# Product-key lookups on one core: diagonals and part of the weighted sum moved to VectorE, landing waits on every fourth gather, dots in place

## The chip, the cores and the metric

The kernel runs on one core of a Trainium2 chip. The metric is the device time of one execution in microseconds (us). TensorE, VectorE, ScalarE, GpSimd and SyncE are called PE, DVE, ACT, POOL and SP here, as in the profile; PEld is the weight load of PE.

## What is computed

256 tokens of 1024 numbers pass through two transformer blocks. The first (convolution, windowed attention, mixture of experts) and the attention and Hyena part of the second lie ahead of everything that is changed. The change is in the last stage, a product-key lookup (`peer`). For each token and each of 8 heads, the 16 best of 128 x 128 keys are found; each pick names one row of a table `u` and the same row of a table `v`, both 16384 x 1024:

```python
def chunk(xc):                                   # 128 tokens
    q = (xc @ wq).reshape(128, 8, 2, half)
    s1 = jnp.einsum('chd,hnd->chn', q[:, :, 0], keys1)
    s2 = jnp.einsum('chd,hnd->chn', q[:, :, 1], keys2)
    v1, i1 = lax.top_k(s1, 16)
    v2, i2 = lax.top_k(s2, 16)
    ...                                          # 256 sums of pairs, and their indices
    best, pos = lax.top_k(cand, 16)
    eidx = jnp.take_along_axis(cidx, pos, axis=-1)
    g = jax.nn.softmax(best, axis=-1)
    a = jnp.einsum('chkd,cd->chk', u_tab[eidx], xc)
    wgt = jax.nn.gelu(a) * g
    return jnp.einsum('chk,chkd->cd', wgt, v_tab[eidx])
```

The result is scaled, added to the residual and normalized. All of it is in f32.

## The kernel before

Tokens lie on the 128 partitions, in two tiles of 128 (t = 0, 1). A tile has 8 x 16 = 128 picks for each token, so it needs 128 gathers from `u` and 128 from `v`. One gather is an indirect DMA of POOL (line 1200): it fetches, for each of the 128 partitions, the table row that `rowid` names there, 128 x 1024 f32, 512 KB. The stage has 512 of them.

**Turns.** The gathers go in 16 turns of 32 rows (`GROUP`), in the order `TURNS`: u0 u1 v0 u2 v1 u3 v2 u4 v3 u5 v4 u6 v5 u7 v6 v7. Turn j covers two heads of tile j // 4. In this text v2[29] is row 29 of turn v2, and a **pair** is 64 gathers, from the first of one v turn to the first of the next.

**Buffers.** There are 28 row buffers of 128 x 1024 (`ROWBUFS`), parts of older tiles; so a row can appear as `ring`, `tok`, `dft` or `idft` in the profile. Each gather takes the buffer that was used longest ago, which in the steady state is the one of the 28th gather before it, and POOL waits until that row has been read (`row_reader`): a u row is read when DVE has taken its dot (`dotted`), a v row when PE has summed it (`summed`) or DVE has added it (`added`). POOL also waits until an earlier gather has landed (`awaited`): the 6th before for the first 64, then the 10th before. POOL issues in order; whatever one gather waits for, all later ones wait for too.

**What happens to a row.** For a u row, `dots_of(j)` on DVE multiplies it with the tokens (in PSUM) and sums along the row (line 2248); the product itself goes to a scratch tile with two slots, `dotjunk`. After 32 dots ACT takes the gelu and `weigh(j)` (DVE) makes the 32 weights. For a v row, `diagonals(j)` on ACT (line 1504) makes a 128 x 128 diagonal matrix of its weights, and `sum_rows(j)` on PE (line 1043) multiplies that matrix with the row, in two halves of 512 columns, and accumulates in PSUM over four turns. In the trace a row of `sum_rows` has 4 weight loads and 4 matmuls. Diagonal i of a turn takes the place of diagonal i of the turn before, so ACT waits until PE has used that one (`summed`). `on_vector(j, i)` names the v rows that DVE adds itself instead (`add_rows`, lines 2281 and around), by one multiply-add into the scratch tile each: the odd rows of v6, and those of v7 but for its last four.

**The order on DVE** is written out by hand (last lines of the listing). For j = 1 to 7: the dots of turn j, then (at j = 5) `into_residual(0)`, which adds the first tile's sum to the residual, (at j = 7) `final_norm(0)`, then `weigh(j)`, then `picks_of(j + 2)`, a chain of some 55 small dependent instructions (MAX8, FIND_INDEX8, MATCH_REPLACE8, from line 2173) that finds the picks for the turn after next and writes their row numbers. Behind the loop come `add_rows(6)`, `add_rows(7)`, `into_residual(1)` and `final_norm(1)`. ACT and PE go through their parts in the same order of turns.

## Time and profile before

| | us |
|---|---|
| median of 3 runs | 1712.99 |
| lowest, highest | 1709.55, 1715.34 |
| the profiled execution | 1716.07 |
| its span in the profile | 1714.3 |
| first gather of the stage | 938.57 |
| last gather of the stage issued | 1691.94 |

The span goes from the first to the last recorded instruction. The lookup stage is the last 45% of it. In that stage the profile is best read by turns: the names `in_peer_u_dram` and `in_peer_v_dram` on POOL's gathers tell which table a row is from, so each change of the name is the start of a turn. v2 starts at 1238.3, u4 at 1278.1, v3 at 1329.0. "remote" and "issue" as the releaser of a wait mean that no recorded instruction ended it. A release put down to an engine that had long been done is not that engine's. The rows that matter are shown in a section of their own below.

### The profile page before, as it was taken

What the parts mean: (1) busy time and instruction counts of PE and PEld (TensorE: products, weight loads), DVE (VectorE), ACT (ScalarE), POOL (GpSimd) and SP (SyncE); (2) the same over time, 40 slices, a digit from 0 to 9 for tenths busy, and PEclk for the clock granted to TensorE, in tenths of its full rate; (3) what the DMA queues carried; (4) which work ended last, traced back from release to release, by engine and by line L of the source; (5) the groups of instructions that cost most, each with busy time, mean ns of one, the idle gap of its engine ahead of it and who ended that gap; (6) DMA issues with size and microseconds to landing.
All of it is one profiled execution on the core that took longest, in us unless ns stands there. A gap on an engine that the chain in (4) does not pass through costs nothing.

```text
span 1714.3 us, 17923 instructions
## 1 busy us (share of the span) xinstructions
PE 1445.6 (84%) x6094; PEld 803.3 (47%) x6094; DVE 925.7 (54%) x2037; ACT 319.2 (19%) x644; POOL 501.7 (29%) x541
## 2 busy tenths in 40 slices
PE   8999989999999999999999865767677685867466
PEld 6878454343434343488877753222223232323122
DVE  5979753232323222555454978492929384744744
ACT  3133231010100111301062103121102020211001
POOL 3000000000000000000000556576666757575763
PEclk9999989999999999999999977787878787888888
DMA  9776959999999999843240978999999989999996
GB/s 312 275 272 216 340 240 429 423 428 429 429 428 428 429 428 428 309 151 144 98 136 17 379 294 318 353 393 362 366 399 337 410 324 409 335 395 338 391 368 233
DMA packets 135357, 565.39 MB, mean 330 GB/s; under 512 B 11513, under 2 KB 17446, under 8 KB 122748
## 3 DMA queue, kind: packets, MB, share of 16 engines
q1 hardware_dynamic: 60668, 295.66, 43.3%
q0 software_dynamic: 74416, 268.84, 41.1%
q8 instruction: 32, 0.52, 0.1%
q14 instruction: 33, 0.27, 0.0%
q10 hardware_dynamic: 208, 0.09, 0.0%
HBM read 563.49 MB, written 1.06 MB: 329 GB/s over the span
## 4 chain that ended last, share of the span: by engine, by line
PE 67%; DVE 12%; issue 11%; DMA 5%; ACT 2%; POOL 1%; another core or an unknown queue 1%; ACTq 0%; DVEq 0%; POOLq 0%; SPq 0%
PE psum L414 47%; PE psum L1043 18%; DVE arena L1656 3%; DVE scratch L2248 2%; DVE arena L1710 2%; DMA ring<-in_peer_v_dram,attnT 2%; DMA ring<-in_peer_u_dram,attnT 2%; POOL ring L1200 1%; DMA ring<-in_ada_w_dram 1%; ACT arena L1504 1%; PE psum L897 0%; PE psum L767 0%; PE psum L773 0%; DMA tok<-in_peer_v_dram,attnT 0%
## 5 line engine op out<-in xcount | busy, mean ns | idle before, releaser
L1043 PE MATMUL psum<-ring,arena 128*128 128x512 f32 x772 | 386.9, 650 | 185.2 <-issue 93.4
L1043 PEld LDWEIGHTS psum<-ring,arena 128*128 128x128 f32 x772 | 157.2, 206 | 411.5 <-issue 346.7
L414 PE MATMUL psum<-ring,arena 128*64 128x512 f32 (+1 forms) x1552 | 340.4, 594 | 1.4 <-DVE arena L1936 1.4
L2248 DVE CUSTOM_DVE_ANT_0 scratch<-ring,psum 128x1024 f32<-128x1024 f32 x216 | 255.1, 1218 | 61.9 <-DMA ring<-in_peer_u_dram,attnT 52.3
L414 PE MATMUL psum<-actT,ring 128*128 128x256 f32 (+1 forms) x1424 | 270.2, 350 | 20.7 <-issue 18.5
L1200 POOL DMA_INDIRECT dft<-in_peer_u_dram,attnT x10 | 9.5, 948 | 927.5 <-DVE attnT L2218 923.5
L414 PEld LDWEIGHTS psum<-actT,ring 128*128 128x128 f32 x1424 | 239.6, 198 | 51.0 <-issue 28.2
L1200 POOL DMA_INDIRECT ring<-in_peer_u_dram,attnT x216 | 204.8, 948 | 166.2 <-issue 60.2
L1200 POOL DMA_INDIRECT ring<-in_peer_v_dram,attnT x218 | 208.9, 958 | 72.7 <-issue 60.9
L414 PEld LDWEIGHTS psum<-ring,arena 128*64 128x64 f32 (+1 forms) x1552 | 109.1, 137 | 217.3 <-issue 203.9
L1504 ACT ACTIVATE arena<-ident,attnT 128x128 f32<-128x128 f32 x226 | 81.2, 396 | 424.5 <-PE psum L1043 184.3
L1978 DVE TENSOR_TENSOR arena<-arena,psum 128x512 f32<-128x512 f32 x16 | 16.9, 1058 | 203.9 <-PE psum L414 203.9
L414 PEld LDWEIGHTS psum<-arena,scratch 128*128 128x128 f32 x544 | 63.4, 192 | 13.0 <-issue 13.0
L414 PE MATMUL psum<-arena,scratch 128*128 128x128 f32 x544 | 67.8, 278 | 0.0
L414 PE MATMUL psum<-tok,arena 128*128 128x512 f32 x128 | 59.2, 605 | 0.0
L414 PE MATMUL psum<-ring,tok 128*128 128x512 f32 x128 | 55.8, 594 | 0.6 <-DVE tok L1791 0.6
L2173 DVE MAX8 qT<-arena 128x8 f32<-128x128 f32 x64 | 16.8, 288 | 64.3 <-remote 44.2
L2002 DVE TENSOR_TENSOR resid<-resid,psum 128x512 f32<-128x512 f32 x64 | 44.0, 688 | 13.8 <-PE psum L414 13.8
L2281 DVE SCALAR_TENSOR_TENSOR scratch<-ring,attnT,scratch 128x1024 f32<-128x1024 f32 x24 | 30.8, 1284 | 36.9 <-DMA ring<-in_peer_v_dram,attnT 35.6
L1996 DVE COPY tok<-psum 128x512 f32<-128x512 f32 x16 | 11.1, 692 | 72.9 <-PE psum L414 72.9
L1656 DVE SCALAR_TENSOR_TENSOR arena<-arena,colsB 128x256 f32<-128x256 f32 x120 | 47.8, 480 | 0.1
L1397 ACT ACTIVATE arena<-psum 128x512 f32<-128x512 f32 x16 | 9.6, 597 | 182.8 <-PE psum L414 182.8
(410 smaller groups left out, 1389.8 us busy)
## 6 DMA issues: line engine op xcount, KB each, us to landing
ring<-in_w_gate_dram SPq DMA_DIRECT2D x32, 2048.0 KB, 11.7
ring<-in_w_up_dram SPq DMA_DIRECT2D x32, 2048.0 KB, 15.6
ring<-in_w_down_dram SPq DMA_DIRECT2D x32, 2048.0 KB, 14.5
ring<-in_w_in_dram SPq DMA_DIRECT2D x15, 2048.0 KB, 12.7
ring<-in_ada_w_dram SPq DMA_DIRECT2D x12, 2048.0 KB, 15.0
ring<-in_w_out_dram SPq DMA_DIRECT2D x4, 2048.0 KB, 7.9
ring<-in_peer_wq_dram SPq DMA_DIRECT2D x4, 2048.0 KB, 15.3
ring<-in_w_attn_out_dram SPq DMA_DIRECT2D x2, 2048.0 KB, 7.7
```

The source lines that it names most:

```text
L414: return nc.tensor.matmul(o, lhsT, rhs, start=(k == 0), stop=(k == n - 1))
L1043: last = nc.tensor.matmul(psum[:, 4 + 2 * t + n, :], diag[:, i, :], rowbufs[b][:, n * 512:(n + 1) * 512], start=first, stop=final)
L1200: pool.indirect_dma_start(out=rowbufs[b], out_offset=None, in_=tab, in_offset=bass.IndirectOffsetOnAxis(ap=rowid[:, j // 4, k:k + 1], axis ...
L1504: nc.scalar.activation(diag[:, i, :], ident[:, :], ACT.Identity, scale=gates[:, j // 4, k:k + 1]).then_inc(ev("diag_ready"), 1)
L1656: V.scalar_tensor_tensor(yT[:, c, :], vpad[:, c, j:j + T], w, yT[:, c, :], ALU.mult, ALU.add).then_inc(ev("tap"), 1)
L1710: v(V.scalar_tensor_tensor(acc, w, scT[:, k, 0:1], acc, ALU.mult, ALU.add), "ada_summed" if done else None)
L1978: V.tensor_tensor(hperm, silu.rearrange("p (q k) -> p q k", k=4), psum[0:BOTH, 4, :].rearrange("p (q k) -> p q k", k=4), ALU.mult).then_in ...
L1996: V.tensor_copy(yrow[:, 512:1024], psum[0:BOTH, 6, :]).then_inc(ev("y_ready1"), 1)
L2002: V.tensor_tensor(r, r, psum[:, MIX_BANK[n, t], :], ALU.add).then_inc(ev("mixed"), 1)
L2173: step(V.max(vals[:, 8 * r:8 * r + 8], src))
L2248: V.tensor_tensor_reduce(dotjunk[:, i % junk, :], rowbufs[b], x, 1.0, 0.0, ALU.mult, ALU.add, dots[:, t, k:k + 1]).then_inc(ev("dotted"), 1)
L2281: V.scalar_tensor_tensor(acc, rowbufs[b], w, acc, ALU.mult, ALU.add).then_inc(ev("added"), 1)
```

## The change

It has five parts, all in the lookup stage.

1. `awaited` returns a row only for every fourth gather (n % 4 == 0); the other gathers have no landing wait.
2. The diagonals of turns 0 to 6 are made by DVE, in blocks of 8 (`MADE`), one TENSOR_TENSOR of 128 x 8 x 128 each: the identity times the weights, both repeated by their access pattern. Block q of turn j is written in `dots_of(j + 1)`, behind dot 8q + 7, and waits for PE's sum of row 8q + 7 of turn j - 1. PE waits for `diag_ready` once for a block. ACT makes the diagonals of turn 7 alone.
3. `on_vector` is true also for rows 1, 5, 9, ... 29 of v0 to v5. These 48 rows are added by DVE; PE and the diagonals' use leave them out, so PE sums 24 rows in such a turn. `add_rows(j - 1)` now stands in DVE's loop, at the end of pass j, behind `weigh(j)` and `picks_of(j + 2)`.
4. The dot writes its product over the row itself, in the row's buffer; `dotjunk` and the wait for the dot before it are gone.
5. `into_residual(0)` now also scales what DVE has added and adds it to the residual, two operations of 128 x 1024 more.

```diff
         finaljunk = actT[:, :, :].rearrange("p c t -> p (c t)").rearrange("p (a d) -> p a d", d=D)
-        dotjunk = scratch
         diag = arena2[:, :].rearrange("p (i c) -> p i c", c=P)
...
             m = n - (6 if n < 64 else 10)
-            return None if m < 0 else row_place(*TURNS[m // GROUP], m % GROUP)
+            return None if m < 0 or n % 4 else row_place(*TURNS[m // GROUP], m % GROUP)
 
         def on_vector(j, i):
-            return i % 2 == 1 and (j == LAST - 1 or (j == LAST and i < GROUP - 4))
+            if j < LAST - 1:
+                return i % 4 == 1
+            return i % 2 == 1 and (j == LAST - 1 or i < GROUP - 4)
 
         picks_on = {eng: list(itertools.accumulate([0] + [int(on_vector(j, i) == (eng == "vector")) for j in range(LAST + 1) for i in range(GROUP)]))
                     for eng in ("vector", "tensor")}
...
+
+        def diagonal_blocks(j):
+            return range(GROUP // MADE) if j < LAST else ()
...
                     b, use = row_place("v", j, i)
                     pe.wait_ge(ev(f"row_in{b}"), 16 * use)
-                    pe.wait_ge(ev("diag_ready"), sums_to(j, i))
+                    if j == LAST:
+                        pe.wait_ge(ev("diag_ready"), GROUP // MADE * LAST + sums_to(j, i) - sums_to(LAST - 1, GROUP - 1))
+                    elif i % MADE == 0:
+                        pe.wait_ge(ev("diag_ready"), GROUP // MADE * j + i // MADE + 1)
...
                         continue
-                    if j:
-                        act.wait_ge(ev("summed"), sums_to(j - 1, i))
+                    act.wait_ge(ev("summed"), sums_to(j - 1, i))
...
                         gate_exp(j + 1)
-                diagonals(j)
+                if j == LAST:
+                    diagonals(j)
...
-            def dots_of(j, picks=range(GROUP), junk=2):
+            def diagonals_made(j, q):
+
+                t, i0 = j // 4, MADE * q
+                k = GROUP * (j % 4) + i0
+                if j:
+                    dve.wait_ge(ev("summed"), sums_to(j - 1, i0 + MADE - 1))
+                elif q == 0:
+                    full(dve, f"ks{NT - 1}3")
+                V.tensor_tensor(diag[:, i0:i0 + MADE, :], rep_(ident[:, :], 1, [P, MADE, P]), rep_(gates[:, t, k:k + MADE], 2, [P, MADE, P]),
+                                ALU.mult).then_inc(ev("diag_ready"), 1)
+
+            def dots_of(j, picks=range(GROUP)):
 
                 t = j // 4
                 x = psum[:, 2 * t:2 * t + 2, :].rearrange("p b c -> p (b c)")
-                    V.tensor_tensor_reduce(dotjunk[:, i % junk, :], rowbufs[b], x, 1.0, 0.0, ALU.mult, ALU.add,
+                    V.tensor_tensor_reduce(rowbufs[b], rowbufs[b], x, 1.0, 0.0, ALU.mult, ALU.add,
                                            dots[:, t, k:k + 1]).then_inc(ev("dotted"), 1)
-                    if i or junk == 1:
-                        dve.wait_ge(ev("dotted"), GROUP * j + i + 2 - junk)
-                dve.wait_ge(ev("dotted"), GROUP * j + picks[-1] + 1)
+                    if j and i % MADE == MADE - 1 and i // MADE in diagonal_blocks(j - 1):
+                        diagonals_made(j - 1, i // MADE)
                 if picks[-1] < GROUP - 1:
                     return
+                dve.wait_ge(ev("dotted"), GROUP * j + picks[-1] + 1)
                 v(V.tensor_copy(stat("dummy", 1), epscol[:, 0:1]), "dots_ready")
 
             def weigh(j):
...
-                    if j == LAST - 1 and i == 1:
+                    if j % 4 == 0 and i == 1:
                         V.tensor_scalar(acc, rowbufs[b], w, None, ALU.mult).then_inc(ev("added"), 1)
                     else:
...
-                if t == 1:
-                    v(V.tensor_tensor(o, o, g2row, ALU.mult))
-                    v(V.tensor_tensor(r, r, o, ALU.add))
+                v(V.tensor_tensor(o, o, g2row, ALU.mult))
+                v(V.tensor_tensor(r, r, o, ALU.add))
                 dve.wait_ge(ev("summed"), sums_to(4 * t + 3, GROUP - 1))
                 for n in range(2):
...
-            dots_of(0, range(0, 4), 1)
+            dots_of(0, range(0, 4))
...
-            add_rows(LAST - 1)
+                add_rows(j - 1)
             add_rows(LAST)
             into_residual(1)
             final_norm(1)
```

Three places show what stands in a row on an engine. **POOL**, where v2's turn ends (its rows 26 to 31) and u4's begins; `row_in` waits are for landings, `dotted`, `summed` and `added` for the reader of the buffer. Before:

```order
245 L1200 DMA ring<-in_peer_v_dram,attnT 128x1024 [waits row_in22,dotted]
246 L1200 DMA ring<-in_peer_v_dram,attnT 128x1024 [waits row_in23,dotted]
247 L1200 DMA ring<-in_peer_v_dram,attnT 128x1024 [waits row_in6,summed]
248 L1200 DMA ring<-in_peer_v_dram,attnT 128x1024 [waits row_in7,summed]
249 L1200 DMA ring<-in_peer_v_dram,attnT 128x1024 [waits row_in8,summed]
250 L1200 DMA ring<-in_peer_v_dram,attnT 128x1024 [waits row_in9,summed]
251 L1200 DMA ring<-in_peer_u_dram,attnT 128x1024 [waits row_in12,summed,rowid_ready]
252 L1200 DMA ring<-in_peer_u_dram,attnT 128x1024 [waits row_in13,summed]
```

After:

```order
176 L1208 DMA ring<-in_peer_v_dram,attnT 128x1024 [waits dotted] x3
177 L1208 DMA ring<-in_peer_v_dram,attnT 128x1024 [waits row_in6,summed]
178 L1208 DMA ring<-in_peer_v_dram,attnT 128x1024 [waits added]
179 L1208 DMA ring<-in_peer_v_dram,attnT 128x1024 [waits summed] x2
180 L1208 DMA ring<-in_peer_u_dram,attnT 128x1024 [waits row_in12,summed,rowid_ready]
181 L1208 DMA ring<-in_peer_u_dram,attnT 128x1024 [waits added]
182 L1208 DMA tok<-in_peer_u_dram,attnT 128x1024 [waits summed] x2
```

The landing waits stand on every fourth row now, and v2[29] waits for `added`: that is DVE's addition of v2[1], whose buffer it takes. The same wait stands on row 29 of each of the turns v0 to v5.

**DVE**, from the last two dots of turn 3 to the beginning of `picks_of(5)`. Before:

```order
881 L2248 ISA scratch,attnT<-ring,psum 128x1024 [waits row_in25,dotted]
882 L2248 ISA attnT 128x1
883 L2255 COPY st<-epscol 128x1 [waits dotted]
884 L2261 TENSOR_REDUCE st<-attnT 128x2 [waits best_exp,dots_ready]
885 L2262 RECIPROCAL st<-st 128x2 [waits dve_step]
886 L2263 TENSOR_TENSOR attnT<-attnT,st 128x32 [waits dve_step]
887 L2266 TENSOR_TENSOR attnT<-attnT 128x32 [waits gelu_done,dve_step]
888 L2173 MAX qT<-arena 128x8 [waits bank_read6,weights_ready]
```

After (L2253 is the block of diagonals):

```order
906 L2267 ISA ring,attnT<-ring,psum 128x1024 [waits row_in24]
907 L2267 ISA attnT 128x1
908 L2267 ISA ring,attnT<-ring,psum 128x1024 [waits row_in25]
909 L2267 ISA attnT 128x1
910 L2253 TENSOR_TENSOR arena<-ident,attnT 128x1024 [waits summed]
911 L2274 COPY st<-epscol 128x1 [waits dotted]
912 L2280 TENSOR_REDUCE st<-attnT 128x2 [waits best_exp,dots_ready]
913 L2281 RECIPROCAL st<-st 128x2 [waits dve_step]
914 L2282 TENSOR_TENSOR attnT<-attnT,st 128x32 [waits dve_step]
915 L2285 TENSOR_TENSOR attnT<-attnT 128x32 [waits gelu_done,dve_step]
916 L2181 MAX qT<-arena 128x8 [waits bank_read6,weights_ready]
```

The fourth block of v2's diagonals stands between the last dot and `weigh(3)`; the wait of each dot for an earlier dot is gone.

**DVE**, where `picks_of(5)` ends and the dots of turn 4 begin. Before:

```order
911 L2217 SCALAR_TENSOR_TENSOR attnT<-vtok 128x32 [waits dve_step]
912 L2218 CAST attnT<-attnT 128x32 [waits dve_step]
913 L2235 TENSOR_TENSOR attnT<-kdup 128x32 [waits rowid_ready]
914 L2248 ISA scratch,attnT<-ring,psum 128x1024 [waits bank_full3,row_in18,bank_full2,best_shift]
915 L2248 ISA attnT 128x1
916 L2248 ISA scratch,attnT<-ring,psum 128x1024 [waits row_in19]
```

After (L2300 is a line of `add_rows(2)`, with v2[1] in the first of its rows):

```order
939 L2225 SCALAR_TENSOR_TENSOR attnT<-vtok 128x32 [waits dve_step]
940 L2226 CAST attnT<-attnT 128x32 [waits dve_step]
941 L2243 TENSOR_TENSOR attnT<-kdup 128x32 [waits rowid_ready]
942 L2300 SCALAR_TENSOR_TENSOR scratch<-ring,attnT,scratch 128x1024 [waits row_in27,best_shift]
943 L2300 SCALAR_TENSOR_TENSOR scratch<-ring,attnT,scratch 128x1024 [waits row_in19,added]
944 L2300 SCALAR_TENSOR_TENSOR scratch<-idft,attnT,scratch 128x1024 [waits row_in1,added]
945 L2300 SCALAR_TENSOR_TENSOR scratch<-ring,attnT,scratch 128x1024 [waits row_in5,added]
946 L2300 SCALAR_TENSOR_TENSOR scratch<-ring,attnT,scratch 128x1024 [waits row_in23,added]
947 L2300 SCALAR_TENSOR_TENSOR scratch<-ring,attnT,scratch 128x1024 [waits row_in9,added]
948 L2300 SCALAR_TENSOR_TENSOR scratch<-ring,attnT,scratch 128x1024 [waits row_in15,added]
949 L2300 SCALAR_TENSOR_TENSOR scratch<-ring,attnT,scratch 128x1024 [waits row_in27,added]
950 L2267 ISA ring,attnT<-ring,psum 128x1024 [waits bank_full3,row_in18,bank_full2,added]
```

The eight additions of v2's rows have come in between the search and the next turn's dots.

## Rows read from the trace of the kernel before

**Rows 1.** The page: busy times, then busy tenths in 40 slices of 42.9 us.

```profile
PE 1445.6 (84%) x6094; PEld 803.3 (47%) x6094; DVE 925.7 (54%) x2037; ACT 319.2 (19%) x644; POOL 501.7 (29%) x541
...
DVE  5979753232323222555454978492929384744744
...
DMA  9776959999999999843240978999999989999996
```

**Rows 2.** Windows by pair: stretch us, length, busy us (instructions), PE clock, DMA share, GB/s.

```profile
1054.30:1146.40 92.10, 63.91 (x128) 26.64 (x128) 62.59 (x150) 20.39 (x50) 60.29 (x65) 0.80 0.97 376
...
1238.30:1329.00 90.70, 63.08 (x128) 26.30 (x128) 55.22 (x132) 14.49 (x36) 60.32 (x64) 0.80 0.96 370
...
1511.30:1603.20 91.90, 62.39 (x128) 26.17 (x128) 41.51 (x73) 12.64 (x28) 60.15 (x64) 0.82 0.97 370
1603.20:1691.90 88.70, 59.68 (x105) 21.34 (x106) 44.48 (x45) 8.72 (x21) 63.26 (x63) 0.81 0.99 381
```

**Rows 3.** Timeline of POOL, the stage's first rows: start, length, operation, idle before.

```profile
939.91 0.97 POOL L1200 DMA_INDIRECT idft<-in_peer_u_dram,attnT  x1 [0.30 <-issue]
941.19 0.94 POOL L1200 DMA_INDIRECT ring<-in_peer_u_dram,attnT  x1 [0.30 <-issue]
```

**Rows 4.** Timeline of POOL where v2's turn ends and u4's begins.

```profile
1278.13 0.95 POOL L1200 DMA_INDIRECT ring<-in_peer_u_dram,attnT  x1 [0.30 <-issue]
1285.77 0.94 POOL L1200 DMA_INDIRECT ring<-in_peer_u_dram,attnT  x1 [6.69 <-remote]
```

**Rows 5.** Waits, 940 to 1714 us: us in total, times, longest.

```profile
POOL ring L1200 <- remote: 40.3, 13, 7.4
...
POOL ring L1200 <- PE psum L1043: 29.8, 24, 3.4
...
POOL ring L1200 <- DMA ring<-in_peer_u_dram,attnT: 8.0, 15, 1.4
```

**Rows 6.** Windows of DVE inside `picks_of(5)`.

```profile
1247.40:1268.30 20.90, 3.26 (x16) 0.92 1.03 410
1268.30:1285.50 17.20, 3.01 (x11) 0.59 0.97 388
1285.50:1295.10 9.60, 8.49 (x28) 0.85 0.71 218
```

**Rows 7.** Timeline of DVE, last dot of turn 3 and first search of `picks_of(5)`.

```profile
1243.42 1.22 DVE L2248 CUSTOM_DVE_ANT_0 scratch<-ring,psum 128x1024 f32<-128x1024 f32 x1
...
1245.82 0.49 DVE L2173 MAX8 qT<-arena 128x8 f32<-128x128 f32 x2
```

**Rows 8.** Windows of all engines, in v2's turn and in v5's.

```profile
core 0: us, PE busy (x) PEld busy (x) DVE busy (x) ACT busy (x) POOL busy (x), PEclk, DMA share, GB/s
1268.30:1279.20 10.90, 3.84 (x5) 1.05 (x4) 1.40 (x7) 0.40 (x1) 8.34 (x9) 0.64 1.02 409
1541.50:1552.00 10.50, 2.77 (x5) 0.94 (x4) 0.00 (x0) 0.40 (x1) 8.06 (x9) 0.80 1.03 410
```

**Rows 9.** Groups by line, 940 to 1714 us: busy us, mean ns, idle before.

```profile
L1504 ACT ACTIVATE arena<-ident,attnT 128x128 f32<-128x128 f32 x226 | 81.2, 396 | 424.5 <-PE psum L1043 184.3 <-remote 125.5 <-issue 105.1
...
L2248 DVE CUSTOM_DVE_ANT_0 scratch<-ring,psum 128x1024 f32<-128x1024 f32 x216 | 255.1, 1218 | 61.9 <-DMA ring<-in_peer_u_dram,attnT 52.3 <-issue 3.5 <-remote 1.6
L2281 DVE SCALAR_TENSOR_TENSOR scratch<-ring,attnT,scratch 128x1024 f32<-128x1024 f32 x24 | 30.8, 1284 | 36.9 <-DMA ring<-in_peer_v_dram,attnT 35.6 <-issue 1.3
```

**Rows 10.** Timeline of all engines at the last gather.

```profile
1691.17 0.19 PEld L1043 LDWEIGHTS psum<-ring,arena 128*128 128x128 f32 x1 [0.43 <-issue]
1691.59 0.19 PEld L1043 LDWEIGHTS psum<-ring,arena 128*128 128x128 f32 x1 [0.23 <-issue]
1691.94 0.94 POOL L1200 DMA_INDIRECT ring<-in_peer_v_dram,attnT  x1 [0.30 <-issue]
...
1693.29 1.23 DVE L2289 TENSOR_TENSOR scratch<-scratch,arena 128x1024 f32<-128x1024 f32 x1
```

**Rows 11.** Windows of v6's turn and of v3's.

```profile
1603.20:1645.30 42.10, 27.64 (x53) 9.83 (x54) 23.94 (x29) 2.24 (x6) 32.34 (x33) 0.89 1.02 404
1329.00:1368.90 39.90, 25.50 (x52) 10.62 (x52) 12.61 (x46) 3.75 (x8) 30.12 (x33) 0.80 1.03 409
```

More of the change, by code:

```diff
@@ L42 @@
 LAST = 7
+MADE = 8
 EPS = 1e-6
@@ L2310, in _ @@
             mix_in(1, 0)
-            dots_of(0, range(0, 4), 1)
+            dots_of(0, range(0, 4))
             mix_in(1, 1)
-            dots_of(0, range(4, 5), 1)
+            dots_of(0, range(4, 5))
             pn_rows(1)
-            dots_of(0, range(5, 8), 1)
+            dots_of(0, range(5, 8))
             half_out("pn", 1, modsc[:, 2, :], mod[:, 24:32, 0])
```

## The prediction

> **What bounds the kernel now.** I read the page first: PE is busy 84% and DVE 54% of the span, but from slice 23 on the DMA row stands at 7 to 9 and DVE's mostly at 2 to 9 by turns: there the transfers are the busiest [rows 1]. So the stage of 512 gathered rows, 938.6 to 1714.3 us, is a stage of its own. I cut it into pairs of turns by the time at which POOL issues the first gather of a v turn. A pair has 64 rows and takes 90.7 to 92.1 us, with the DMA engines busy 96 to 97% of it, ACT 9 to 20 us, DVE 42 to 63 us, POOL 60 us [rows 2]. The pace of the stage is POOL's: a gather takes 0.94 us and the next comes 0.30 us behind, 1.245 us a row, and it does so at the stage's very first rows too, when nothing is awaited [rows 3]. 64 rows at that pace are 79.7 us. **A pair loses 11 to 12 us**, and the timeline of POOL has them in two pieces: a hole of 6.7 us behind the first u row that follows a v turn (1278.13, then 1285.77; such a hole stands in every pair, in the sums as "remote", 40.3 us in 13), and up to 3.4 us each at some rows that wait for PE's sums, 29.8 us in 24 [rows 4, 5].
>
> Why the hole? The rows ahead of it tell. While POOL still issues at pace, in v2's turn, the other engines starve. DVE's search for the top 16 (`picks_of`) should be a dense chain; its first 11 instructions are. Then in 20.9 us it starts 16 instructions, 3.26 us of work, in the next 17.2 us 11, and in the 9.6 us from 1285.5 on 28 instructions with 8.49 us of work [rows 6, 7]. The release is the same moment at which POOL's hole ends, 7.4 us after POOL's last gather. From 1268.3 on PE has the same illness: 5 matmuls in 10.9 us, with its data there. In v5's turn, where DVE has nothing to do at all, PE starts 5 in 10.5 us too [rows 8]. So PE is not fed faster when DVE asks for nothing: each engine gets its instructions slowly as long as the DMA engines are full (share 1.03), and all recover when the gathers drain. POOL's own hole is the last of these.
>
> The Trainium skill, "Runtime: NRT & Kernel Launch", section on instruction fetch, lets an engine's instruction memory be refilled in large blocks, ahead of need; by that a chain of small instructions would not be held up, and the forecast below would fall to the first rival. This trace speaks against it with 16 starts in 20.9 us, without saying why.
>
> **The change part by part.**
>
> *Every fourth landing wait alone.* POOL has one instruction less on three rows of four. The waits never ended anything of size: those on u transfers are 8.0 us in 15 [rows 5], a good part of it the usual 0.30 us a row, and rows without them run at the same 1.245 us [rows 3]. Between 0 and, if the 0.30 us were all instruction, 0.3 x 48 = 14 us a pair; the first rows exclude that, so 0.
>
> *Diagonals by DVE.* Of ACT's 226 small activations at 396 ns [rows 9] 206 go. They stood beside other work (ACT itself waits 184 us for PE on this line, [rows 9]); nothing gained on the path. DVE gets 28 blocks 128x1024. The nearest row is 1.23 us [rows 10]; four a turn are 4.9 us, between dots that follow each other at 1.15 us while rows arrive at 1.245 us. DVE falls behind by 4 us and ends u's dots about 1.2 us later than now (only the last block stands behind the last landed row). Each waits for the PE sum of the turn before, 8 rows at once; PE with 24 rows instead of 32 is at most as late as now.
>
> *Dots in place.* One wait less a dot; the dot keeps its 1.22 us [rows 9]. Nothing on the path, fewer instructions for DVE (a third of a turn's).
>
> *Every fourth v row added by DVE.* PE loses 48 rows of 4 records; with 0.43 us from one weight load to the next [rows 10] that is 1.72 us a row, 8 rows a turn, 13.8 us. This ends the waits for PE's sums, about 4 us a pair (29.8 us in all, [rows 5]). DVE adds 8 x 1.28 = 10.3 us [rows 9], in time it has. `into_residual(0)` grows by two operations of 1.22 us [rows 10] in a turn with room.
>
> *The new wait.* Here is the point. Of 28 buffers, the gather v[29] takes the one of v[1] of its own turn. Now that wait is for PE's sum of v[1]; after the change it is for DVE's add of v[1] (order fence on POOL). DVE comes to it only behind the turn's last dots, `weigh`, and the whole of `picks_of` (order fences on DVE). Behind v[29] on POOL's queue stand all later gathers.
>
> The clock of one turn, from v[0]'s issue: u's last dot ends at +6.3 us now (the last dot starts at 1243.42 and takes 1.22, against 1238.3, [rows 2, 7]), +7.5 with the block, `weigh` 1.2 us more, picks start at +8.8. v[28] is issued at 28 x 1.245 = +34.9, and v[29] is due at +36.1.
> - Fed at full speed, picks take about 16 us (1.6 us, then 6.3 us of work in 38.1 us, then 8.5, [rows 6, 7]): end +25, add +26. No stall, 10 us to spare.
> - Starved as now, they don't come through in time. Starving lasts until the gathers drain: v[28] is the last, so +34.9 + 7.4 = +42.3. In those 33.5 us DVE does 33.5 x 27 / 38.1 = 24 instructions where it now did 27, so 31 of the 55 are left, 10.6 us at 28 in 9.6; other turns had up to 13 us left by the same count, and I take 11.5. Picks end at +53.8, the add at +55.1. **v[29] stalls 55.1 - 36.1 = 19 us**, 18 to 21.
>
> In that case the old hole has no more reason (the drain has happened just before), nor have the waits for PE: the pair costs 79.7 + 19 = 98.7 us, against 91.4 now: +7.3, and with the range +6.5 to +9.5. I take +8, since six or so further rows get small waits when DVE works off 8 adds and late dots. The hang-up meets the five turns v0 to v4, the ones with picks behind their dots: 5 x 8 = +40. The pair from v5 on has no picks, its add of row 1 is done by +10, PE's waits are gone: between -12 (no hole) and 0; I take -4, the waits. The last pair and the tail keep their shape: 16 adds there as now; from the last gather (1691.94) to the end 22.4 us [rows 10]. **Sum: +36 us.**
>
> What speaks against DVE beside POOL: the Trainium skill ("SBUF — State Buffer", section Who interferes with whom) says that a DVE instruction with two inputs in SBUF holds up a GpSimd one that reads SBUF. In v6's turn, where DVE adds 16 rows, POOL needs 32.3 us for 33 gathers against 30.1 in v3's turn [rows 11]: 0.14 us for each add. For 8 adds and 4 blocks that is at most 1.7 us a pair, and in the sum it would be 10 us in all; inside a stall it is hidden.
>
> **The rivals.**
> - *A, DVE is fed (faster).* DVE has a third fewer instructions in the dots, POOL and ACT far fewer. If the shortage comes after so many instructions and now falls behind the picks, nothing stalls at v[29]. The holes of POOL then come more rarely, since it has 1.25 instructions a row instead of 2: if one of 7.3 us comes every 102 rows (64 x 2 / 1.25), a pair is 79.7 + 4.6 = 84.3, 7.1 less; x 6 = -43, 1670 us. For it: PE and POOL start to starve later than DVE, each after a number of instructions of its own. Against it: DVE starves from the picks' start on, and the add, block and dots of a turn are still about 80 instructions.
> - *B, DVE is fed half better (no change).* It decides from where the picks end: before v start +35 there is no stall. With 1.4 times the supply 34 instructions come in the starved time, 21 are left, 7.2 us, the stall is 14.7 and the pair 94; x 5 = +13, less 4 for v5 and up to 10 in the last pair: 1713 to 1722.
> - *C, worse (slower still).* Without the small waits that now let the engines catch up, DVE starves already in the dots; v rows then wait for dots too, one more hole of 7 us in some pairs: 5 x 5 us on top, 1775.
> - *D, POOL hindered alone:* up to +10 us with A's gain halved; falls in the range.
> - *That it doesn't do what it says:* the order shows that it does.
>
> **How the numbers follow.** The profiled run took 1716.07 us (span 1714.3), the median of the runs is 1712.99, 3.1 lower. +36 gives 1752 by the first and 1749 by the second; I predict 1749. Chances: forecast 0.48, C 0.09, B 0.13 (of which 0.10 within 0.3%, 5 us, which is about what a measurement of this kernel can tell), A with D 0.30. So slower 0.60, same 0.10, faster 0.30. The forecast's own range is 1738 to 1764 (5 x 6.5 - 8 and 5 x 9.5 + 3). To leave out at most 0.2 the range must reach to A's middle, where some of the hole stays: 1676 to 1770.
>
> **What would show it.** In the changed kernel's trace: a hole of 18 to 21 us in POOL before the gather of v[29] in turns v0 to v4, released by DVE's line 2300; none of 7 us behind the first u row; hardly a wait of POOL for PE; picks with some 27 us of idle time; pairs of 98 to 100 us but for v5's at 84 to 88; PE behind the landings by less than now; DMA share of a pair below 0.92. If DVE's picks end within 17 us of their start and the pairs are at 84, A is right and my reading of what starves DVE was wrong. A stall at v[29] of under 12 us would make it B.

## The result: 1776.9 us, 3.75% slower, and the profile after

| | before | after |
|---|---|---|
| median of 8 runs, us | 1713.22 | 1776.90 |
| lowest to highest | 1708.84 to 1716.89 | 1774.45 to 1780.82 |
| ratio, 95% interval | | 1.0375 (1.0359 to 1.0391) |
| span of the profiled run, us | 1714.3 | 1774.0 |

The changed kernel is 64 us slower. The forecast was slower by 36 us, 1749, with a range up to 1770: the direction and the wait that makes the loss were right, the size was not, and the time lies above the range. The page after, with the rows that answer to [rows 1]:

```profile
PE 1367.6 (77%) x5902; PEld 769.0 (43%) x5902; DVE 1012.6 (57%) x2115; ACT 244.4 (14%) x436; POOL 523.4 (30%) x541
...
DVE  4978752222222323555538986938659295773764
...
DMA  9776969999999999543407887995959789599997
```

Where the DMA row had mostly 8 and 9 from slice 23 on, it now drops to 5 in one slice of every few: in five of the pairs the transfers stop once. POOL's 541 instructions are the same, but busy 21.7 us longer. The pairs, as in [rows 2], with the v turn of the same number first (stretch, length, busy us of PE, PEld, DVE, ACT, POOL with counts, PE clock, DMA share, GB/s):

```profile
1055.90:1157.00 101.10, 49.91 (x96) 20.71 (x96) 80.35 (x168) 3.02 (x4) 63.01 (x64) 0.74 0.87 340
1157.00:1261.60 104.60, 49.85 (x96) 20.40 (x96) 68.52 (x146) 3.02 (x4) 62.49 (x64) 0.71 0.82 322
1261.60:1365.70 104.10, 49.77 (x96) 20.59 (x96) 68.23 (x146) 3.02 (x4) 63.00 (x64) 0.73 0.82 323
1365.70:1471.70 106.00, 50.60 (x96) 20.74 (x96) 69.36 (x148) 3.02 (x4) 63.54 (x64) 0.71 0.82 321
1471.70:1574.40 102.70, 48.98 (x96) 20.04 (x96) 72.85 (x152) 3.02 (x4) 63.44 (x64) 0.73 0.83 326
1574.40:1664.30 89.90, 50.68 (x96) 20.35 (x96) 52.08 (x80) 6.54 (x12) 63.73 (x65) 0.73 0.96 370
1664.30:1756.15 91.85, 62.35 (x118) 23.19 (x119) 47.73 (x50) 9.36 (x22) 66.89 (x64) 0.83 0.96 370
```

The five pairs with a search of picks take 518.5 us, where five at the 91.4 us that the prediction set against them took 457; the one without it takes 89.9. What ends POOL's waits (us in all, times, longest) answers to [rows 5]:

```profile
POOL ring L1208 <- DVE scratch L2300: 44.8, 2, 22.9
...
POOL ring L1208 <- DVE scratch L2298: 38.9, 2, 20.1
...
POOL idft L1208 <- DVE scratch L2300: 23.2, 1, 23.2
POOL ring L1208 <- remote: 14.5, 7, 4.7
```

Five waits, 106.9 us, end with DVE's add (lines 2298 and 2300). POOL's waits for PE's sums (line 1051, `ring`) are down from 29.8 us to 0.9 us in 3. One of the five in POOL's timeline, where [rows 4] were read before: v2[28] and v2[29].

```profile
1297.01 0.95 POOL L1208 DMA_INDIRECT ring<-in_peer_v_dram,attnT  x1 [0.31 <-issue]
1319.83 1.86 POOL L1208 DMA_INDIRECT ring<-in_peer_v_dram,attnT  x1 [21.87 <-DVE scratch L2300]
1321.99 1.02 POOL L1208 DMA_INDIRECT ring<-in_peer_v_dram,attnT  x1 [0.30 <-issue]
```

And DVE in the same turn, in its timeline (last block of diagonals, `weigh`, first search, end of the picks, first two adds) and in windows as in [rows 6]:

```profile
1271.02 1.23 DVE L2253 TENSOR_TENSOR arena<-ident,attnT 128x1024 f32<-128x1024 f32 x1 [1.31 <-issue]
1280.15 0.15 DVE L2274 COPY st<-epscol 128x1 f32<-128x1 f32 x1 [7.90 <-remote]
...
1289.26 0.49 DVE L2181 MAX8 qT<-arena 128x8 f32<-128x128 f32 x2 [1.21 <-issue]
...
1318.04 0.19 DVE L2243 TENSOR_TENSOR attnT<-kdup 128x32 f32<-128x32 f32 x1
1318.27 2.61 DVE L2300 SCALAR_TENSOR_TENSOR scratch<-ring,attnT,scratch 128x1024 f32<-128x1024 f32 x2
```

```profile
1269.70:1289.20 19.50, 2.13 (x7) 0.93 1.03 409
1289.20:1306.00 16.80, 3.24 (x16) 0.71 0.83 333
1306.00:1318.20 12.20, 11.73 (x48) 0.83 0.00 1
```

The starving that the prediction read in [rows 6] is there again and begins earlier: between 1269.7 and 1289.2 DVE starts 7 instructions, in the next 16.8 us 16 of the search's, and the other 48 in the 12.2 us from 1306.0 on, 9.0 us behind POOL's last gather. In those 12.2 us no gather is in flight (DMA share 0.00).

### The profile page after: what moved, and what is told of

Read it like the earlier page. It is cut to its first block, busy times and chain, and to the rows that moved or that the text cites. A ratio compares the mean times of both kernels' runs of the same rounds, so it can differ in the third digit from the quotient of the medians.

```text
span 1774.0 us, 16662 instructions
## 1 busy us (share of the span) xinstructions
PE 1367.6 (77%) x5902; PEld 769.0 (43%) x5902; DVE 1012.6 (57%) x2115; ACT 244.4 (14%) x436; POOL 523.4 (30%) x541
## 4 chain that ended last, share of the span: by engine, by line
PE 53%; DVE 18%; issue 11%; POOL 10%; DMA 5%; another core or an unknown queue 1%; ACT 1%; SPq 0%; DVEq 0%; POOLq 0%; ACTq 0%
PE psum L419 44%; POOL ring L1208 8%; PE psum L1051 8%; DVE ring L2267 6%; DVE arena L1664 3%; DMA ring<-in_peer_v_dram,attnT 2%; DVE arena L1718 2%; DMA ring<-in_peer_u_dram,attnT 1%; DMA ring<-in_ada_w_dram 1%; DVE arena L2253 1%; POOL tok L1208 1%; DMA ring<-in_w_in_dram 1%; DVE tok L2267 1%; POOL idft L1208 0%
## 5 line engine op out<-in xcount | busy, mean ns | idle before, releaser
L1051 PE MATMUL psum<-ring,arena 128*128 128x512 f32 x608 | 319.2, 673 | 300.1 <-DMA ring<-in_peer_v_dram,attnT 233.3
L1051 PEld LDWEIGHTS psum<-ring,arena 128*128 128x128 f32 x608 | 127.7, 215 | 489.0 <-issue 296.5
L2267 DVE CUSTOM_DVE_ANT_0 ring<-ring,psum 128x1024 f32<-128x1024 f32 x216 | 252.8, 1217 | 25.1 <-DMA ring<-in_peer_u_dram,attnT 18.6
L1208 POOL DMA_INDIRECT ring<-in_peer_v_dram,attnT x218 | 219.7, 1008 | 154.7 <-issue 61.3
L419 PEld LDWEIGHTS psum<-actT,ring 128*128 128x128 f32 x1424 | 239.6, 198 | 48.1 <-issue 22.9
L1208 POOL DMA_INDIRECT ring<-in_peer_u_dram,attnT x216 | 212.2, 983 | 106.8 <-issue 61.6
L2300 DVE SCALAR_TENSOR_TENSOR scratch<-ring,attnT,scratch 128x1024 f32<-128x1024 f32 x64 | 82.2, 1285 | 49.2 <-DMA ring<-in_peer_v_dram,attnT 37.7
L1051 PE MATMUL psum<-dft,arena 128*128 128x512 f32 x40 | 22.5, 677 | 47.7 <-DMA dft<-in_peer_v_dram,attnT 39.8
L1944 DVE TENSOR_TENSOR arena<-psum,xgain 128x1024 f32<-128x1024 f32 x17 | 20.8, 1225 | 37.0 <-PE psum L419 37.0
## 6 DMA issues: line engine op xcount, KB each, us to landing
ring<-in_w_down_dram SPq DMA_DIRECT2D x32, 2048.0 KB, 14.5
ring<-in_ada_w_dram SPq DMA_DIRECT2D x12, 2048.0 KB, 14.9
ring<-in_peer_wq_dram SPq DMA_DIRECT2D x4, 2048.0 KB, 11.3
```

What stands on the lines that cost most here:

```text
L419: return nc.tensor.matmul(o, lhsT, rhs, start=(k == 0), stop=(k == n - 1))
L1051: last = nc.tensor.matmul(psum[:, 4 + 2 * t + n, :], diag[:, i, :], rowbufs[b][:, n * 512:(n + 1) * 512], start=first, stop=final)
L1208: pool.indirect_dma_start(out=rowbufs[b], out_offset=None, in_=tab, in_offset=bass.IndirectOffsetOnAxis(ap=rowid[:, j // 4, k:k + 1], axis ...
L1944: V.tensor_tensor(xT, psum[:, 0:2, :].rearrange("p b (k c) -> p (b k) c", k=4), rep_(xgain[:, :], 2, [P, KD, BOTH]), ALU.mult).then_inc(ev ...
L2267: V.tensor_tensor_reduce(rowbufs[b], rowbufs[b], x, 1.0, 0.0, ALU.mult, ALU.add, dots[:, t, k:k + 1]).then_inc(ev("dotted"), 1)
L2300: V.scalar_tensor_tensor(acc, rowbufs[b], w, acc, ALU.mult, ALU.add).then_inc(ev("added"), 1)
```

## The experiments

Pair means the one that begins with v2. Hole is the longest stop of POOL in a pair and the row that it stands before (for v[29] and u[5] the mean of five), the usual 0.30 us between gathers included. The ratio is to the kernel before as it ran beside the run: medians 1711.8 for e1 to e4, 1714.0 for e5 to e8, 1712.1 for e9 to e12, 1717.8 for e13 to e16.

| run | edit | us | ratio to before (95%) | pair, us | hole, us |
|---|---|---|---|---|---|
| after | all parts | 1776.9 | 1.0375 (1.0359 to 1.0391) | 104.1 | 21.4 at v[29] |
| e1_no_vector | part 3 undone | 1709.9 | 0.9992 (0.9976 to 1.0007) | 90.4 | 4 to 8 at u[1] |
| e2_two_adds_first | 2 adds before the picks | 1760.8 | 1.0301 (1.0270 to 1.0332) | 101.1 | 11.3 at u[5] |
| e3_late_rows | DVE adds rows 15 to 29 | 1712.8 | 0.9997 (0.9978 to 1.0017) | 91.6 | 3 to 7 at u[1] |
| e4_waits_only | before with part 1 | 1710.9 | 0.9997 (0.9978 to 1.0016) | 91.0 | 6 to 8 at u[1] |
| e5_ten_extra | before, 10 more gathers | 1729.8 | one run | 90.9 | 6 to 8 at u[1] |
| e6_half_rows_before | before, half the bytes | 1714.7 | one run | 90.9 | 3 to 4 at u[1], again at u[2] |
| e7_half_rows_after | after, half the bytes | 1778.4 | one run | 104.0 | 21.7 at v[29] |
| e8_act_diagonals | part 2 undone | 1781.5 | 1.0381 (1.0351 to 1.0411) | 103.8 | 23 at v[29] |
| e9_pause_after | after, 4 pauses a pair | 1761.0 | 1.0283 (1.0258 to 1.0308) | 98.0 | none at v[29] |
| e10_pause2_after | longer pauses | 1793.3 | 1.0461 (1.0415 to 1.0506) | 101.9 | none at v[29] |
| e11_pause_before | before, 4 pauses a pair | 1750.6 | 1.0220 (1.0194 to 1.0247) | 96.0 | none |
| e12_throttle | before, 4 in flight | 1819.9 | 1.0619 (1.0586 to 1.0651) | 104.8 | none |
| e13_rare_pause_after | after, 2 short pauses | 1773.8 | 1.0333 (1.0293 to 1.0372) | 102.7 | 18.3 at v[29] |
| e14_rare_pause_before | before, 2 short pauses | 1720.8 | 1.0021 (1.0003 to 1.0039) | 92.0 | 3 to 5 at u[0] |
| e15_short_pause_before | shorter ones | 1719.1 | 1.0009 (0.9993 to 1.0025) | 91.4 | 3 to 6 at u[0] to u[2] |
| e16_rare_pause_no_vector | e1 with e14's pauses | 1717.2 | 1.0005 (0.9989 to 1.0021) | 92.9 | 3 to 4 at u[0] |

**Which part costs.** e1 takes DVE's adds of v0 to v5 out, and with them part 5, and leaves the rest of the change. The edit without its lines on part 5:

```diff
         def on_vector(j, i):
-            if j < LAST - 1:
-                return i % 4 == 1
-            return i % 2 == 1 and (j == LAST - 1 or i < GROUP - 4)
+            return i % 2 == 1 and (j == LAST - 1 or (j == LAST and i < GROUP - 4))
```

> The changed kernel without its part 3 (and 5): PE sums all rows of v0 to v5 again, DVE adds none of them; diagonals by DVE, dots in place and fewer landing waits stay. My theory (the new wait of v[29] for DVE's add behind a starved picks chain makes the loss): no hole at v[29]; 5 x 21 us of holes gone, PE's waits and perhaps a hole of 7 us behind the first u row back; 1690 to 1715 us. Rival 1 (DVE's blocks of diagonals or the dots in place slow POOL or the landings): a pair still takes 98 us or more, 1750 us or more.

Met: 1709.9. Part 3 makes the whole loss, and the other parts together make no difference that can be measured. The waits of POOL are of the kinds of before again, the hole ("remote", 40.3 us before) and PE's sums (line 1049; 29.8 us before):

```profile
POOL ring L1206 <- remote: 41.1, 13, 7.6
...
POOL ring L1206 <- PE psum L1049: 18.8, 22, 2.6
```

e4 puts part 1 alone on the kernel before (`return None if m < 0 or n % 4 else row_place(...)`).

> The kernel before with part 1 alone: landing waits on every fourth gather. My theory: waits never bound, so within 0.3% of before (1708 to 1718 us), unless POOL's hole behind the first u row goes because POOL has fewer instructions: then 6 x 4 to 7 us less, 1673 to 1690 us.

1710.9, no difference, as the likelier half said; the hole stays, so it doesn't hang on how many instructions POOL has.

**Is it the order of adds and picks?** e2 puts two adds ahead of the search (`add_rows` is given bounds for it, not shown):

```diff
+                split = 6 if j + 2 <= LAST else 0
+                add_rows(j - 1, 0, split)
                 if j + 2 <= LAST:
                     picks_of(j + 2)
-                add_rows(j - 1)
+                add_rows(j - 1, split, GROUP)
```

> The changed kernel with the adds of rows 1 and 5 of each v turn ahead of the search of picks; the other six stay behind it. The next buffer that waits for the search is then that of v[9], taken by u[5], 8 rows or 10 us later. If DVE stays starved until the gathers drain (my theory), the hole moves to u[5] and shrinks by what the search gets done in 10 more starved us (7 instructions, some 3 to 6 us): hole 15 to 20 us, 1745 to 1770 us. Rival (the shortage ends by itself after some 37 us): the hole shrinks by 10 us, 1727 us.

The time, 1760.8, is in my range. The hole at v[29] is gone and stands at u[5], where I put it: five waits for DVE's add of v[9], 45.7 us in 4 and 10.9 in 1, so 11.3 each and not 15 to 20; stops of 3 to 6 us at u[3] and u[4] stand before it. e3 gives DVE the rows 15, 17, ... 29:

```diff
             if j < LAST - 1:
-                return i % 4 == 1
+                return i % 2 == 1 and 15 <= i < 30
```

> The changed kernel with other rows for DVE: 15, 17, ... 29 of v0 to v5, still 8 a turn, behind the search. The first buffer that waits for them is taken by u[11], at v start + 53.5 us instead of 36.1. My theory: a hole before u[11] of about 12 us (starved until then, then the search's rest), none at v[29]; 1735 to 1750 us. Rival (picks come through in time without the drain): no hole, 1675 to 1700 us.

Neither. No hole is at v[29], and u[11] waits for DVE's add in four turns, but only 2.1 us. The time is that of before: the old hole at u[1] is back (waits on "remote" 38.7 us in 11), DVE recovers in it, and its search ends at about the time at which u[11] is due. So the loss needs both: the adds behind the search, and an early row among them. POOL's waits for PE fell from 29.8 [rows 5] to 9.7 us, but its gathers became longer, 1.00 us in the mean against 0.95.

e8 undoes part 2, so ACT makes all diagonals (`diagonal_blocks` empty, ACT's and PE's waits as before).

> The changed kernel with its part 2 undone: ACT makes all diagonals, one for each row that PE sums; DVE no blocks. If the blocks delay the picks and hold up POOL (two inputs in SBUF), a gather goes back from 0.99 to 0.97 us or below and the hole at v[29] from 21 to 19 us: 1755 to 1768 us. If they cost nothing: 1774 to 1780 us.

The gathers did become shorter, a mean of 0.967 us against 0.994 in the changed kernel (0.952 before, all 512). But the holes grew to 21.0 to 24.2 us (18.5 to 22.9 in the changed kernel, both without the usual 0.30), and the time did not fall: 1781.5, next to the second branch. Over the five pairs 64 rows without the hole take 81.3 us and the hole 22.6, against 82.6 and 21.1: what POOL gains it waits longer at v[29]. In the time of the whole, diagonals on DVE neither cost nor bring anything here.

**What starves the engines?** e6 and e7 fetch only 512 numbers a partition from v0 on, with the same instructions; e7 also writes the dot's product into the scratch tile and waits for each dot. The rows are then other pieces of the tables, and the other half of each buffer is stale, so the sums are not the reference's.

```diff
-                    pool.indirect_dma_start(out=rowbufs[b], out_offset=None, in_=tab,
+                    pool.indirect_dma_start(out=rowbufs[b] if turn < 2 else rowbufs[b][:, 0:D // 2], out_offset=None,
+                                            in_=tab if turn < 2 else tab.rearrange("e (h d) -> (e h) d", h=2),
```

> The kernel before, in which each gather from turn v0 on fetches 512 numbers a partition and not 1024 (pieces of other rows; half the sums' data are stale). Instructions and their counts are the same, the DMA engines are half empty. My theory (engines starve because the DMA engines are full): picks_of(5) is dense, 16 us from start to end; PE's weight loads come at full pace; POOL's hole shrinks to about the 2 to 4 us of a landing. 1650 to 1685 us. Rival (each engine slows down after so many instructions, whatever the transfers do): the same idle times in the picks and on PE.

> The changed kernel with the same half gathers from v0 on, and with the dot's product in the scratch tile from turn 1 on, each dot waited for (that holds the kept half of a buffer finite). My theory: picks dense, done at v start + 27, no hole before v[29], about the time of the kernel before with half gathers or below: 1650 to 1685 us. Rival (the add comes too late by DVE's work alone): holes of 10 us or more at v[29], 1700 us or more.

My theory fell with both. In e6 the windows of DVE in `picks_of(5)` and of all engines, at the places of [rows 6, 8]:

```profile
1247.40:1268.30 20.90, 3.34 (x16) 0.95 0.72 210
1268.30:1284.00 15.70, 2.93 (x10) 0.66 0.66 195
```

```profile
1268.30:1279.20 10.90, 3.20 (x4) 1.05 (x4) 1.31 (x6) 0.40 (x1) 8.21 (x9) 0.73 0.71 210
```

16 instructions in 20.9 us as before, PE 4 matmuls in 10.9 us where it had 5, with 210 GB/s and not 410, and a DMA share of 0.7; the gathers' queue moved 45744 packets in all and not 74416. In e7 the five holes at v[29] are 44.2 (2), 40.7 (2) and 23.8 us, the time 1778.4. **Full DMA engines are not what starves the others.** The stop at u[1] is halved in e6, but a second one of the same length follows at u[2]. POOL's pace, too, is its own: 1.25 us a row with half the bytes.

e5 puts ten gathers ahead of the first, landed before it.

```diff
+                    if turn == 0 and i == 0:
+                        for x in range(10):
+                            bx = row_of[x][0]
...
+                            pool.indirect_dma_start(out=rowbufs[bx], out_offset=None, in_=tab,
+                                                    in_offset=bass.IndirectOffsetOnAxis(ap=rowid[:, 0, x:x + 1], axis=0)).then_inc(
+                                                        ev("bcast_in"), 16)
+                        pool.wait_ge(ev("bcast_in"), 16 * (7 + 10))
```

> The kernel before with 10 more gathers ahead of the first (into the first ten buffers, landed before the first real one), some 20 us more in all. It asks what sets POOL's hole of 7 us behind the first u row, which stands at gathers 97, 161, 225, ... of the stage, 64 apart, with 2 instructions a row as with 1.25. If it comes after every 64 gathers (a ring of descriptors that must drain), it moves 10 gathers forward, to row 23 of the v turns. If it hangs on the turn's place in the program (table change, instruction supply, my reading), it stays at u[1].

The hole stays at u[1], the second branch. POOL's last v gather of the turn is at 1292.89, so u4[0] is at 1294.13, and the stop stands before u4[1], as in [rows 4]:

```profile
1294.13 0.94 POOL L1209 DMA_INDIRECT ring<-in_peer_u_dram,attnT  x1 [0.30 <-issue]
1302.09 0.95 POOL L1209 DMA_INDIRECT ring<-in_peer_u_dram,attnT  x1 [7.02 <-remote]
```

So it does not come at a fixed number of gathers: with the ten extra ones in the count, all six holes come 10 later. That leaves the turn's place in the program. The distance from POOL's last pause, by which the next expectations go, is no rule: the five holes behind the first stand 43 to 48 gathers behind the last gap of 3.2 us or more in the kernel before, but 50 to 64 in e1.

**What the hole waits for, and the others.** The order fence names it: u4[1] takes the buffer of v2[5] and waits for `summed`. The trace also has the times of most semaphore increments (of `summed` 188 in the kernel before, for 226 rows), which the views shown here leave out. In the kernel before PE ends v2[5] at 1258.22, but the increments of `summed` come at 1254.00, 1264.50, 1275.71 and 1285.51, while PE ends a row every 1.7 us until 1268.5; u4[1] starts at 1285.77. If none between is missing, the last of these is v2[5]'s. Four of the six holes end 0.26 us behind a recorded increment of `summed`. But for the first pair, the row is PE's sixth of the turn each time: v[5], so u[1], in the kernel before, e1, e3, e4 and e5; v[7], so u[3], where DVE has rows 1 and 5 (e2, and u7 of the changed kernel). So the hole is POOL's wait for `summed`, and the increments come late, v2[5]'s by 27 us. A missing increment counts as late in this table, but e9 has 45 of 178 missing, no fewer than the changed kernel with 38:

| 1060 to 1600 us | ends of a row's sum on PE | with an increment within 0.06 us |
|---|---|---|
| e12, at most four gathers in flight | 162 | 151 |
| e9, pauses | 143 | 94 |
| after | 129 | 51 |
| before | 192 | 17 |

In the changed kernel PE ends 13 rows of v2 from 1272.21 to 1302.15 and one increment is recorded (1289.93); eight more come from 1306.05 to 1306.48, at the moment from which DVE runs at pace again. Eight in 0.4 us stand at that moment in each of the five turns. DVE's search is a chain in which nearly every instruction waits for an increment of `dve_step`: of 70 idle times of over 1 us before such a one (kernel before, 1060 to 1560 us), 52 end within 0.06 us behind an increment. What holds the increments back is not shown, and they may not be all: PE's matmuls of one row, with no wait between them, stand 2.8 us apart in the same stretch (1271.51, 1274.32, 1277.11).

Pauses of POOL are the next test. e9 makes each 16th gather wait for the 3rd before it, e10 for the 2nd; e11 does the same to the kernel before (with part 1), and e12 lets every gather wait for the 4th before it.

```diff
-            m = n - (6 if n < 64 else 10)
+            m = n - (6 if n < 64 else 3 if n % 16 == 0 else 10)
```

> The changed kernel with one more real wait: every 16th gather waits until the 3rd before it has landed (5.4 us after its issue, so POOL pauses about 1.7 to 2 us). Half the bytes left the starving as it was, so full DMA engines are not its cause; it came some 45 gathers after POOL's last pause. Theory S (an unbroken run of gathers uses something up, which a pause of 2 us gives back): picks dense, no hole at v[29] beyond 3 us, four pauses of 2 us a pair, pairs of 88 to 92: 1690 to 1715 us. Rival (starving hangs on the steady rate, a short pause gives nothing back): holes at v[29] of 15 us or more and the pauses on top, 1775 to 1800 us.

> As the run before it, with a wait for the 2nd gather before, so pauses of about 3 us. Theory S: as there with 4 us more a pair, 1710 to 1735 us, and surely no starving. Rival: 1785 to 1815 us.

> The kernel before with landing waits on every fourth gather, and each 16th gather waiting for the 3rd before it. Theory S: no hole of 7 us behind the first u row, picks dense, some waits for PE stay: pairs of 86 to 90, 1680 to 1705 us. Rival: holes and pauses both, 1730 to 1750 us.

> The kernel before, but every gather from v0 on waits for the landing of the 4th before it (not the 10th): some 5.4 us for 4 gathers, a pace of 1.35 us and never more than four in flight. Theory S in the form that POOL's share of time counts: starving weaker or gone, holes gone, 64 x 1.35 = 86.4 a pair, 1685 to 1700 us. If only true pauses of 2 us help: starving as before, holes stay, 1735 to 1760 us.

No time is in theory S's range. e10's lies in the rival's, e11's 0.6 us above it, e9's and e12's outside both. The traces don't bear the rival out: with pauses the search runs nearly or wholly at pace, and no hole is at v[29]. DVE in e9, first search of `picks_of(5)`, its end, first adds:

```profile
1262.01 0.49 DVE L2181 MAX8 qT<-arena 128x8 f32<-128x128 f32 x2
...
1276.69 0.19 DVE L2243 TENSOR_TENSOR attnT<-kdup 128x32 f32<-128x32 f32 x1
1276.92 2.61 DVE L2300 SCALAR_TENSOR_TENSOR scratch<-ring,attnT,scratch 128x1024 f32<-128x1024 f32 x2
```

The search takes 14.9 us where it took 29.0 in the changed kernel, the first adds are done long before v[29], and POOL has no hole there. Over the five turns it takes 14.5 to 16.1 us in e9, 15.5 to 18.5 in e10, 18.2 to 22.0 in e11 and 14.5 to 14.9 in e12. What I had wrong is the price of a pause. POOL in e9 at a pause:

```profile
1300.01 1.09 POOL L1208 DMA_INDIRECT ring<-in_peer_v_dram,attnT  x1 [0.30 <-issue]
1305.35 1.40 POOL L1208 DMA_INDIRECT ring<-in_peer_u_dram,attnT  x1 [4.25 <-DMA ring<-in_peer_v_dram,attnT]
```

It is 3.5 to 4 us in the mean and not 2: from the issue of the awaited gather to that of the waiting one 7.5 us pass in e9 (mean of 27; here 1297.5 to 1305.35), and not 5.4. The 8.6 us of e13's expectation is a misreading of the same pauses. Four of them are 14 to 16 us a pair, more than the 11 lost before (e11, 96.0), and less than the 21 of the changed kernel (e9, 98.0). e12 waits at most gathers, 104.8 us for a pair or 1.64 a row.

The last four ask for rarer and shorter pauses: one at each turn's first gather, for the 4th before it (e13, e14, e16) or the 5th (e15): `m = n - (6 if n < 64 else 4 if n % 32 == 0 else 10)`.

> The changed kernel; the first gather of every turn from v0 on waits for the landing of the 4th before it (a pause of some 2.4 us by the 8.6 us to landing that the pauses before showed), so two pauses a pair. If a pause restores what a run of 32 gathers uses up: picks mostly dense, holes at v[29] of 0 to 5 us, pairs of 82.6 + 5 + 0 to 5: 1690 to 1725 us. If 32 gathers are too many between pauses: holes of 15 us or more, 1775 us or more.

> The kernel before with landing waits on every fourth gather and the same pause at each turn's first gather. Pairs of 79.7 + 4.8 = 84.5 us and a little for PE: 1672 to 1692 us, faster than both kernels. If the pause is too rare, the 7 us hole stays and the pauses come on top: 1715 to 1735 us.

> As the run before it, but waiting for the 5th gather before: pauses of about 1.2 us. If they are long enough: 1665 to 1685 us. If a pause must reach 2 us to restore anything (as the kernel before's own gaps suggest): the holes stay, 1708 to 1725 us.

> The changed kernel without its adds by DVE (as e1_no_vector), with the pause of e14. Differs from e14 by diagonals on DVE and dots in place. As e14, plus the slower gathers of e1 (0.02 to 0.03 us each, 10 us in all): 1680 to 1700 us.

One short pause a turn is too rare. In e13 the pause of 2.4 us stands right at v2[0] (1264.1), and between 1270 and 1290 DVE still starts 16 instructions in 20 us; the holes at v[29] shrink from 21.4 to 18.3 us, the two pauses take that back. e14 to e16 end where the kernel before does or up to 0.4% above it: no version here is faster than it.

## Why the prediction was right and wrong

- *The new wait of v[29], and the hole there in five turns:* right, in place, releaser, number and kind. The old hole at u[1] and POOL's waits for PE went, as said. e1, e2 and e3 show that early rows added behind the search are its cause, by taking them out, moving two of them and giving DVE later ones. The signs on size failed: holes of 18.5 to 22.9 us against 18 to 21, pairs of 101 to 106 against 98 to 100, 89.9 for v5's against 84 to 88.
- *The step that failed* is the sum of a pair, "79.7 + 19 = 98.7". It measured 82.6 + 21.1 = 103.7, so both terms were too small; the next two points take them one by one.
- *"v[29] stalls 55.1 - 36.1 = 19 us":* mis-sized, 21.1 us on the mean over a row's 1.245. The end of the starving was put at +42.3 (7.4 us behind the last gather); in v2's turn it came at +44.4 (9.0 us behind it). What was then left took 12.2 us against my 11.5. That this came out near is luck: DVE starved from the last block on, so the search began at +27.7, not at +8.8, and 48 of its 64 instructions (not some 55) were left, not 31; but they ran at 3.9 a us and not at the 2.9 of [rows 6]. Together 2.1 us a pair, 10 in all.
- *"79.7" for 64 rows:* the larger miss. 64 rows without the hole took 82.0 to 83.1 us. The gathers' mean rose from 0.952 to 0.994 us. The prediction had this price, at most 1.7 us a pair from [rows 11], and set it to nothing, "inside a stall it is hidden". It isn't: the blocks run beside the gathers of the u turn, and the first add ends the stall, so the adds run beside the gathers behind it (v2[29] takes 1.86 us and not 0.95). In the five pairs 41 gathers beside a block take 1.13 us and 34 beside an add 1.14, the others 0.94: 1.6 and 1.4 us a pair. Of these 2.9 us 0.7 were in my allowance, so 11 us in all. The two terms are not independent, though: in e8, without the blocks, the rows are 1.3 us shorter and the hole 1.5 longer.
- *The Trainium skill, "SBUF — State Buffer", section Who interferes with whom:* two inputs in SBUF hold up a GpSimd instruction that reads SBUF, and the trace agrees. Beside the adds and the blocks, with two inputs in SBUF, a gather takes 1.13 to 1.14 us; beside the dots, whose second input is in PSUM, 0.94 (143 gathers in the five pairs), as with no long instruction of DVE beside it. Without adds (e1) the mean is 0.98, without blocks (e8) 0.97.
- *The rest:* the pair from v5 on lost 2.0 us, not 4, with stops of 2.5 and 4.7 us left at u7[3] and u7[4]; the last pair became 3.1 us longer; the tail from the last gather to the end is 17.8 us and not 22.4, since less was left for PE (4.5 us gained); before v0 1.6 us more. With 5 x 12.3 this is 59.7 us, the difference of the spans.
- *Why the engines starve:* "each engine gets its instructions slowly as long as the DMA engines are full" was wrong. Half the bytes change neither the starving nor the hole at v[29] (e6, e7). "POOL's own hole is the last of these" was wrong as well: it is a wait for `summed`, whose increments come late. The estimate came out near since both readings share the one thing that it used: the starving ends when the gathers have drained.
- *The Trainium skill, "Runtime: NRT & Kernel Launch", section on instruction fetch:* by it the fetch runs ahead of need. The prediction took the 16 starts in 20.9 us as speaking against that. They don't: most of them follow a late increment, and no run here tests the fetch.
- *The rivals:* A fell, for DVE was not fed better by fewer instructions; even without the adds (e1) the pair stays at 90.4. B fell with the stall of 21 us. C named the right amount, 1775, in part by luck: DVE did starve already behind the dots, but no further hole came. D's slower POOL is there, 15 us in the five pairs, on top of the stall.

Open: what holds the increments back while POOL issues gathers. Shown is that it is not bandwidth, that the hole at u[1] is POOL's wait for a late `summed`, that mean pauses of 3.5 to 4.7 us every 16 gathers end the starving or most of it, and that one of 2.4 us every 32 does not.

## What to carry to other kernels

When a buffer's reader moves to another engine, look at what stands ahead of it in that engine's program: the new wait costs the whole queue ahead, at the speed which that engine has at that time, and not the reader's own work. If that engine is slow there for a reason that ends only when the waiting one stops, the two feed each other, and the wait lasts until all in flight has landed plus the rest of the queue. Price interference on the pace-setting engine for all its instructions, also where a stall follows.

## What was not expected of the hardware

- While POOL issues indirect gathers without a pause, DVE and PE (matmuls and weight loads together) fall to some 0.6 to 0.8 instructions a us after a while, at 410 GB/s and at 210 GB/s alike, and recover when no gather is in flight.
- In that time semaphore increments come late: v2[5]'s in the kernel before 27 us behind the end of its sum, and eight in 0.4 us once the gathers have drained in the changed kernel. With at most four gathers in flight (e12) 151 of 162 come within 0.06 us.
- A gather of half the size (256 KB) is issued no faster: 1.25 us a row. POOL's issue, not the bytes, sets the pace.
- The time to landing depends on what is in flight: 5.4 us had promised 1.35 us a row with four in flight (e12), it was 1.64; and at e9's pauses 7.5 us passed.
- A multiply-add or product on DVE with both inputs in SBUF makes the issue of a gather beside it longer, 1.13 to 1.14 us and not 0.94.
